# A decoder layer on eight cores: the u and v rows of each expert gathered apart, u sixteen picks ahead

### What is the reference?

```python
top_s, flat = lax.top_k(cand, PEER_TOPK)              # 16 experts of each head
experts = e1 * PEER_N_KEYS + e2
gate = softmax(top_s)
act = gelu(einsum('chkd,cd->chk', expert_u[e_c], x_c))  # u row times the token
out = einsum('chk,chkd->cd', g_c * act, expert_v[e_c])  # weighted sum of v rows
```

### What does the change do?

Each gather takes rows of 8 KB of one table, 1 MB, into one slot; the table of row numbers holds 2e for u and 2e + 1 for v. The order is u of picks 0 to 15, then v0, u16, v1, u17, and so on to v15, u31, and then v16 to v31 alone. The v rows of the last two picks still come in halves. The computation, the order of the picks on the engines and the slots of the weights stay as they are.

```diff
-GATHERED = [("uv", n) for n in range(SPLIT)] + [(table, n) for table in "uv" for n in range(SPLIT, CHOICES)]
...
+AHEAD = 2 * GATHERS
+GATHERED = [("u", n) for n in range(AHEAD)]
+for _n in range(CHOICES):
+    GATHERED.append(("v", _n))
+    if _n + AHEAD < CHOICES:
+        GATHERED.append(("u", _n + AHEAD))
+GATHER_UNIT = {g: WEIGHT_UNITS + k for k, g in enumerate(GATHERED)}
...
-        if u in HELD and len(HELD[u][0]) == 2:
-            taken = min((group for group in TOUCHING if len(group) == 2 and all(k in freed for k in group)),
-                        key=lambda group: max(freed[k] for k in group))
...
-                    dve.tensor_copy(experts[rows, pair, :], expert_f[rows, slots]).then_inc(chosen, 1)
+                    for x in range(2):
+                        dve.tensor_scalar(rows_of[rows, x, pair * GATHERS:(pair + 1) * GATHERS], expert_f[rows, slots], 2.0, float(x),
+                                          ALU.mult, ALU.add).then_inc(chosen, 1)
...
-                if j == 0:
-                    pool.wait_ge(chosen, 2 * (pair + 1))
-                if n == SPLIT:
-                    pool.wait_ge(chosen, 2 * PAIRS + 8)
+                if table == "u" and n % GATHERS == 0:
+                    pair = n // GATHERS
+                    pool.wait_ge(chosen, 4 * (pair + 1) + (4 if pair == PAIRS - 1 else 0))
                 wait_slot_free(pool, unit)
...
-                if n < SPLIT:
-                    to, table, index = place_of_all(unit), a["peer_uv"], experts[:, pair, j:j + 1]
-                else:
-                    x = "uv".index(tables)
-                    to, table, index = place(unit), pairs_of_rows, last_rows[:, x, n - SPLIT:n - SPLIT + 1]
-                pool.indirect_dma_start(to, None, table, bass.IndirectOffsetOnAxis(ap=index, axis=0)
+                x = "uv".index(table)
+                pool.indirect_dma_start(place(unit), None, pairs_of_rows, bass.IndirectOffsetOnAxis(ap=rows_of[:, x, n:n + 1], axis=0)
                                         ).then_inc(rows_in[SLOT[unit]], 16)
```

More of the change, by code:

```diff
@@ L126 @@
 CHOICES = PAIRS * GATHERS
-SPLIT = CHOICES - 2
+HALVED = CHOICES - 2
 CHOOSE_AFTER = {3: 3}
-GATHERED = [("uv", n) for n in range(SPLIT)] + [(table, n) for table in "uv" for n in range(SPLIT, CHOICES)]
[L130 to L134, removed]
+AHEAD = 2 * GATHERS
[5 more added lines that the diff above has]
+GATHER_UNIT = {g: WEIGHT_UNITS + k for k, g in enumerate(GATHERED)}
+UNITS_ALL = WEIGHT_UNITS + len(GATHERED)
+HELD = {u: g for g, u in GATHER_UNIT.items()}
 SLOT_X, SLOT_MEM, SLOT_OWN, SLOT_HEADS, SLOT_FLAT, SLOT_MID = (
@@ L351, in layer_kernel @@
         expo = sb("expo", [P, PAIRS, TOPK])
-        experts = sb("experts", [P, PAIRS, GATHERS], U32)
-        last_rows = sb("last_rows", [P, 2, CHOICES - SPLIT], U32)
+        rows_of = sb("rows_of", [P, 2, CHOICES], U32)
         last_halves = sb("last_halves", [P, 2, 2], U32)
@@ L380, in layer_kernel @@
         rows_in = [sem(f"rows_in{k}") for k in range(SLOTS)]
-        half_in = [[sem(f"half_in{which}{half}") for half in range(2)] for which in range(CHOICES - SPLIT)]
+        half_in = [[sem(f"half_in{which}{half}") for half in range(2)] for which in range(CHOICES - HALVED)]
         used = sem("used")
@@ L465, in gather_landed @@
         def gather_landed(eng, table, n):
[L467 to L470, removed]
+            unit = GATHER_UNIT[table, n]
+            slot = SLOT[unit]
+            eng.wait_ge(rows_in[slot], 16 * sum(SLOT[u] == slot for u in GATHER_UNIT.values() if u <= unit))
+            return slots[slot]
         bias_loads = [(rel[0:BUCKETS, :], a["rel_bias"]), (rel[BUCKETS:BUCKETS + 1, :], a["c_neg"]), (hot[:, :], a["c_hot"])]
@@ L903, in _ @@
                     n = GATHERS * pair + j
-                    rows = place(GATHER_UNIT["v", n]) if n >= SPLIT else gather_landed(pe, "v", n)
+                    rows = place(GATHER_UNIT["v", n]) if n >= HALVED else gather_landed(pe, "v", n)
                     for q in range(GRP):
-                        if n >= SPLIT and q % 2 == 0:
-                            pe.wait_ge(half_in[n - SPLIT][q // 2], 16)
+                        if n >= HALVED and q % 2 == 0:
+                            pe.wait_ge(half_in[n - HALVED][q // 2], 16)
                         mm = pe.matmul(big[1][q * TOK:(q + 1) * TOK, :], diag[:, pair % 2, j, :], rows[:, q * 512:(q + 1) * 512],
@@ L1346, in choose @@
                     rows, slots = slice(half * P // 2, (half + 1) * P // 2), slice(half * GATHERS, (half + 1) * GATHERS)
-                    dve.tensor_copy(experts[rows, pair, :], expert_f[rows, slots]).then_inc(chosen, 1)
+                    for x in range(2):
+                        dve.tensor_scalar(rows_of[rows, x, pair * GATHERS:(pair + 1) * GATHERS], expert_f[rows, slots], 2.0, float(x),
+                                          ALU.mult, ALU.add).then_inc(chosen, 1)
                     if pair == PAIRS - 1:
                         for x in range(2):
-                            dve.tensor_scalar(last_rows[rows, x, :], expert_f[rows, slots][:, SPLIT - CHOICES:], 2.0, float(x),
-                                              ALU.mult, ALU.add).then_inc(chosen, 1)
                             dve.tensor_scalar(last_halves[rows, :, x], expert_f[rows, slots][:, GATHERS - 2:GATHERS], 4.0,
@@ L1419, in _ @@
             for gather in GATHERED:
-                tables, n = gather
-                pair, j = divmod(n, GATHERS)
+                table, n = gather
                 unit = GATHER_UNIT[gather]
-                if j == 0:
-                    pool.wait_ge(chosen, 2 * (pair + 1))
-                if n == SPLIT:
-                    pool.wait_ge(chosen, 2 * PAIRS + 8)
+                if table == "u" and n % GATHERS == 0:
+                    pair = n // GATHERS
+                    pool.wait_ge(chosen, 4 * (pair + 1) + (4 if pair == PAIRS - 1 else 0))
                 wait_slot_free(pool, unit)
-                if gather in GATHERED[-2:]:
+                if table == "v" and n >= HALVED:
                     for half in range(2):
                         pool.indirect_dma_start(place(unit)[:, half * UNIT // 2:(half + 1) * UNIT // 2], None, halves_of_rows,
-                                                bass.IndirectOffsetOnAxis(ap=last_halves[:, n - SPLIT, half:half + 1], axis=0)
-                                                ).then_inc(half_in[n - SPLIT][half], 16)
+                                                bass.IndirectOffsetOnAxis(ap=last_halves[:, n - HALVED, half:half + 1], axis=0)
+                                                ).then_inc(half_in[n - HALVED][half], 16)
                     continue
-                if n < SPLIT:
-                    to, table, index = place_of_all(unit), a["peer_uv"], experts[:, pair, j:j + 1]
-                else:
-                    x = "uv".index(tables)
-                    to, table, index = place(unit), pairs_of_rows, last_rows[:, x, n - SPLIT:n - SPLIT + 1]
-                pool.indirect_dma_start(to, None, table, bass.IndirectOffsetOnAxis(ap=index, axis=0)
+                x = "uv".index(table)
+                pool.indirect_dma_start(place(unit), None, pairs_of_rows, bass.IndirectOffsetOnAxis(ap=rows_of[:, x, n:n + 1], axis=0)
                                         ).then_inc(rows_in[SLOT[unit]], 16)
```

### What did one profiled run look like?

How to read it: one execution, slowest core, us unless ns; L and a number is a source line. 1 busy time by engine, 2 the same in 40 slices (tenths; PEclk the granted TensorE clock), 3 DMA queues, 4 the chain that set the end, 5 groups by cost and what they waited for, 6 DMA issues and landing times.

```text
span 793.5 us, 7390 instructions; the slowest of 8 cores (790.6 to 793.5 us)
## 1 busy us (share of the span) xinstructions
PE 555.7 (70%) x3160; PEld 249.9 (31%) x3160; DVE 214.1 (27%) x509; ACT 66.3 (8%) x171; POOL 47.1 (6%) x47
## 2 busy tenths in 40 slices
PE   2999989997997866756799999397677233222323
PEld 2865763343332422222266422133332000000000
DVE  1301000012102211110200010043488953444435
ACT  0000000002002110100100000001022100000001
POOL 1010000000000000000000000000030221121400
PEclk9999998887887777977988887676695555555555
DMA  8999999999999999999999999999999999999994
GB/s 266 341 328 335 345 340 351 344 346 342 342 348 335 351 341 343 343 352 344 349 344 343 346 344 335 341 344 346 344 343 342 348 349 336 344 338 349 349 339 164
DMA packets 18127, 267.24 MB, mean 337 GB/s; under 512 B 2390, under 2 KB 2859, under 8 KB 3760
## 3 DMA queue, kind: packets, MB, share of 16 engines
q1 hardware_dynamic: 12544, 199.05, 72.7%
q0 software_dynamic: 5408, 67.65, 24.8%
q10 hardware_dynamic: 144, 0.08, 0.0%
HBM read 266.50 MB, written 0.28 MB: 336 GB/s over the span
## 4 chain that ended last, share of the span: by engine, by line
DMA 55%; PE 39%; DVE 3%; ACT 1%; issue 1%; SPq 0%; DVEq 0%; POOLq 0%
DMA t_ring<-stream 36%; DMA t_ring<-peer_uv,t_experts 15%; PE acc L559 11%; PE big L607 10%; PE big L594 7%; DMA t_ring<-peer_uv,t_last_halves 5%; PE big L751 2%; PE big L908 2%; PE fold L548 1%; DVE t_ring L1374 1%; PE att L642 1%; PE big L671 1%; ACT t_probs L944 1%; PE att L652 0%; PE acc L896 0%
## 5 line engine op out<-in xcount | busy, mean ns | idle before, releaser
L908 PE MATMUL big<-t_ring,t_diag 128*32 128x512 f32 x256 | 63.1, 1056 | 118.6 <-DVE t_diag L1380 113.3
L1374 DVE CUSTOM_DVE_ANT_0 t_ring<-t_ring,t_x_rep 128x2048 f32<-128x2048 f32 x32 | 73.3, 2291 | 73.0 <-DMA t_ring<-peer_uv,t_experts 72.6
L559 PE MATMUL acc<-t_ring,t_x_own 128*32 128x512 f32 x528 | 79.5, 708 | 19.2 <-DMA t_ring<-stream 19.0
L1076 DVE STREAM_TRANSPOSE t_partial<-acc 128x512 f32<-128x512 f32 (+1 forms) x37 | 25.9, 699 | 202.8 <-PE acc L559 169.9
L1439 POOL DMA_INDIRECT t_ring<-peer_uv,t_experts x30 | 33.9, 1129 | 654.8 <-DVE t_experts L1347 540.2
L908 PEld LDWEIGHTS big<-t_ring,t_diag 128*32 128x32 f32 x256 | 6.9, 140 | 175.2 <-DVE t_diag L1380 163.5
L594 PE MATMUL big<-t_x_all,t_ring 128*128 128x256 f32 x224 | 54.2, 403 | 0.9 <-DMA t_ring<-stream 0.9
L607 PE MATMUL big<-t_ring,t_x_all 128*128 128x512 f32 x96 | 52.1, 706 | 0.0
L594 PEld LDWEIGHTS big<-t_x_all,t_ring 128*128 128x128 f32 x224 | 44.9, 204 | 10.7 <-issue 3.1
L559 PE MATMUL acc<-t_ring,t_o_nsa 128*32 128x512 f32 x128 | 21.8, 773 | 24.7 <-DMA t_ring<-stream 24.7
L607 PE MATMUL big<-t_ring,t_mem_t 128*128 128x512 f32 x64 | 35.3, 709 | 1.5 <-issue 1.5
(11 more groups left out here) (246 smaller groups left out, 475.5 us busy)
## 6 DMA issues: line engine op xcount, KB each, us to landing
t_ring<-stream SPq DMA_DIRECT2D x43, 2048.0 KB, 34.1
t_ring<-stream SPq DMA_DIRECT2D x21, 4096.0 KB, 31.5
t_ring_mid<-stream SPq DMA_DIRECT2D x5, 1024.0 KB, 34.4
t_ring_flat<-stream SPq DMA_DIRECT2D x5, 1024.0 KB, 36.9
t_ring<-stream SPq DMA_DIRECT2D x4, 1024.0 KB, 23.4
t_x_all<-x_all SPq DMA_DIRECT2D x1, 2048.0 KB, 11.4
t_mem_t<-mem_t SPq DMA_DIRECT2D x1, 2048.0 KB, 27.1
t_ring<-stream SPq DMA_DIRECT2D x1, 896.0 KB, 14.4
```

Source lines behind the costliest of these rows:

```text
L559: mm = pe.matmul(acc[lit(name) % 2][j * TOK:(j + 1) * TOK, :], tokens[:, GRP * m + j, :], w[:, j * 512:(j + 1) * 512], start=m == 0, stop= ...
L908: mm = pe.matmul(big[1][q * TOK:(q + 1) * TOK, :], diag[:, pair % 2, j, :], rows[:, q * 512:(q + 1) * 512], start=pair + j == 0, stop=pair ...
L1076: dve.transpose(partial[:, n % 2, 0:cols], acc[n % 2][:, 0:cols]).then_inc(acc_taken[n % 2], 1)
L1374: dve.tensor_tensor_reduce(rows, rows, x2_rep[:, :], 1.0, 0.0, ALU.mult, ALU.add, dots[:, pair, j:j + 1]).then_inc(dotted, 1)
```

### How fast was the old version?

| What | us |
|---|---|
| Device time, median of 3 runs (795.25 to 796.04) | 795.39 |
| The profiled execution, its span on the slowest core | 793.5 |
| Spans of the eight cores | 790.6 to 793.5 |
| First gather issued | 582.5 |
| First dot starts | 604.6 |
| Choice of pair 3, on VectorE | 617.7 to about 628 |
| Last gather issued (a half of v) | 747.8 |
| A gather from issue to landing, median | 42.7 |

### Faster or slower?

The kernel needs nearly the same time, 0.44% more.

The changed kernel takes 799.48 us (median of 5 runs, 799.24 to 800.14) against 795.67 us for the kernel before in the same comparison: ratio 1.0044, 95% interval 1.0032 to 1.0057, 3.8 us slower.

The account below looks back on a forecast made before the run. The prediction took the transfers to bound the kernel from 582 us on, with the last half row of v setting the end. Its terms summed as 795.4 + 0 + 0 + 0.6 = 796.0 us, between 792.5 and 800.5.

Parts of the forecast that it names:

- What bounds the kernel: From 582 us on the transfers bound the kernel; the last half row of v, landing at 785.58 us, sets the end.
- The dots at the end bring nothing: At the end, the dots of the last picks and their diagonals leave, but aren't on its path: gain 0.
- u alone doesn't run the queue dry: In the new phase of u alone VectorE falls behind, but 7 to 9 MB stay under way: gain or loss 0.
- The price of smaller rows: Over 60 pieces of 8 KB rows, 0.03 us each: 2 us at most, counted as 0.6 us.
- the count of 0.6: The 0.6 us counted for smaller rows, since full queues at both sizes ran at about the same rate.
- The rival that was named: Smaller rows cost 0.05 us or more a megabyte through the 60 MB, 3 us: 798.5 us; slower by over 0.2%: 0.34.
- the sum: The whole kernel's forecast time: 795.4 + 0 + 0 + 0.6 = 796.0 us.

### Why the prediction missed by 3.5 us

**What bounds the kernel: right.** The forecast said that from 582 us on the transfers set the time, and the landing of the last half row of v the end. From 600 to 780 us the DMA share (the mean busy share of a core's 16 DMA engines) is 1.00 before and after, and the half row was awaited until 785.58 us before and 789.33 after. The difference of 3.75 us is about the loss (795.67 to 799.48 us, ratio 1.0044, interval 1.0032 to 1.0057).

**The dots at the end bring nothing: right.** The last dot moved from 780.20 to 740.22 us and the kernel became no faster, because TensorE waited for v in both.

**u alone doesn't run the queue dry: right.** The forecast said that VectorE would fall behind while only u rows came, and that enough transfers would still be under way. VectorE was behind at the start as forecast, and the DMA share stayed at 1.00 from 600 to 640 us. That the lead of u is free a run in nearly the old order shows: with rows of 8 KB in the order u0, v0, u1, v1 the kernel took 1.0042 of the kernel before (1.0030 to 1.0054), the changed kernel beside it 1.0038 (1.0026 to 1.0051). With all u rows laid out ahead of all v rows it took 1.0043, so the addresses of u alone don't cost either.

**The price of smaller rows: here it failed.** The forecast took 0.03 us a gather from two gathers of 8 KB rows at the end of the kernel before (dots 3.11 us apart, against 3.08), called 2 us the most that it could be, and counted 0.6. It measured 3.8 us over 60 gathers, 0.063 us each, and that includes what 30 more gathers cost, for which the forecast had no term of its own. Two gathers were too small a sample (their 256 packets a core averaged 378.9 ns, about half of a 16 KB packet), with a wait for a semaphore and a dot at each end, and the count of 0.6 leaned on stretches that move rows of 16 KB with a few small packets among them; no stretch of the kernel before had 8 KB rows alone over more than some 6 us. Yet its trace held a sign of the price: the 1,792 packets of 8 KB a core in its weight stream averaged 388.6 ns, where half of one of 16 KB there took 378.7. The rival that was named, 0.05 us or more a megabyte and 798.5 us, is what came about. The chance for slower by over 0.2% was put at 0.34, below the 0.41 for no change, so the likeliest case was the wrong one. That 799.5 lay in the range of 792.5 to 800.5 is owed to its width, not to the sum.

**The main cause.** The expert rows are moved in pieces of 8 KB instead of 16 KB while the DMA engines have no time to spare. Over 180 us of gathers the rate falls from 343 to 338 GB/s at full share. A packet (one contiguous piece, moved by one engine) of 8 KB took 384.6 ns where half of one of 16 KB took 378.05, and 7,680 of them on 16 engines make 3.1 us. While the engines are always busy this is the lower rate told once more, and not a second proof. In three further runs with 8 KB rows, on another chip, the packets took 3.9 to 5.1 ns more than half of a 16 KB packet of their own weight stream, which makes 1.9 to 2.4 us. Three runs bear on the parts of the loss:

- 30 more small gathers in the kernel before, all expert rows still 16 KB, cost 1.1 us (ratio 1.0014, 1.0006 to 1.0023). So the number of gathers alone explains about a third of the loss, and at its upper bound a half. Of the 1.1 us, 0.3 are the small packets that were added with them; and they had 16 rows each, so what 128 rows a gather cost GpSimd isn't in it.
- The weights in packets of 8 KB instead of 16 and 32, with as many transfers and the gathers as before, took 1.0210 of the kernel before; their new layout alone took 1.0046. So the smaller packets cost some 1.6%, 13 us over 178 MB, or 0.07 us a megabyte; the gathers lost 0.06, or 0.04 without the 1.1 us for their number. That the 8 KB pieces of one partition lay 1 MB apart in the first of these runs, and joined in the second, could have a part in the 13 us and wasn't tried alone.
- The v rows cut once more, to 4 KB, took 1.0072 of the kernel before, 2.6 us above the changed kernel (0.2 to 4.7 by the bounds). It has 30 gathers more as well, so it fits both parts.

The two parts together account for the loss; how it divides is known only within the intervals (1.1 us for the gathers' number with bounds of 0.5 and 1.9, the rest of 3.8 for the rows' size).

**What stays open.** The loss isn't even over time. Counted from the packet records of one execution in stretches of 10 us over eight cores, the changed kernel moves 326 to 332 GB/s from 170 to 140 us before the end of its transfers and again from 70 to 60 us before it, and between these 335 to 344, where the kernel before moves 338 to 348. The runs with 8 KB rows in the old order and in the other layout have such low stretches too, down to 320 and 326 GB/s, some at the same places and some not. So a constant price a packet is only an average. What makes these stretches, and whether other picks would move them, wasn't tried. In the weight stream with 8 KB packets the lower rate is there in nearly every slice of the profile.

The Trainium skill, page "HBM Reference", section "Specifications (TRN2)", gives about 358 GB/s a core when both cores of a pair load the memory at once. The trace agrees in so far as no core of the kernel before holds more than 345 GB/s from 100 to 500 us or more than 343 from 600 to 780 us, with every engine busy. No run here had one core alone, so where the 6.5 ns are spent, at the engines or at the memory, stays open as well.

### What carries over to other kernels?

Where the DMA share is 1.00, look at the mean time of a packet by size before rows are cut, for a share of 1.00 hides that the engines do less: 343 and 338 GB/s read the same. Cutting the contiguous run to 8 KB, from 16 or 32, cost 0.04 to 0.07 us a megabyte here, and the added gathers some 0.04 us each, so a freer order must buy more than that on the path that ends last. Finishing the dots 40 us earlier was worth nothing, since the kernel waited for bytes.

### What did the runs show of the hardware that was not expected?

Gathers into 64 partitions at a time were far slower than into 128: with rows still 16 KB, the rate fell to 215 GB/s at full DMA share on the slowest core and to between 219 and 268 on the others. A packet took 1,111 ns on average, against 756 in the kernel before on another chip, and the kernel took 1.13 of its time before. The Trainium skill, page "SBUF — State Buffer", section "Door 1: The DMA port swizzle (why `[64,N]` ≈ `[32,N]`)", says that partitions 0 to 63 reach only the even ones of the 16 ports and 64 to 127 the odd ones; "DMA: Bandwidth & Descriptors", section "Where 436 GB/s comes from", gives 435.2 GB/s for all 16 ports, so an estimate from it for half of them is 217.6 GB/s. The trace agrees on the slowest core, at 215, and nearly on four more, at 219 to 223. The other three, at 239, 252 and 268, moved more than half of the ports would; the two gathers of a pick may have run partly side by side there, which isn't shown.

Laying the weights of a transfer out as one block in memory, instead of rows 1.5 MB apart, made the kernel slower by 0.46% (1.0029 to 1.0062), not faster. Why wasn't tried.
